# Regrouping loads and VectorE block transposes in place of transposing DMAs, and larger rings behind the spectral stage

**Profiler page.** One profiled execution on the slowest core, in us unless ns is written; L12 is line 12 of the kernel. 1 busy time (PEld: TensorE's weight loads), 2 busy tenths in 40 slices (PEclk: granted clock), 3 DMA queues, 4 the chain that ended last, 5 costly groups with the idle time before them and its releaser, 6 DMA issues.

```text
span 4236.4 us, 101207 instructions; the slowest of 8 cores (4218.1 to 4236.4 us)
## 1 busy us (share of the span) xinstructions
PE 3982.8 (94%) x34368; PEld 2355.6 (56%) x34368; DVE 2551.9 (60%) x4653; ACT 1950.2 (46%) x3935; POOL 325.7 (8%) x561
## 2 busy tenths in 40 slices
PE   5667579999999999999999999999999999999998
PEld 3444345555555555555555555555555555555554
DVE  5667436665665666666566666666665666666565
ACT  4445334444444444444444444444444444444443
POOL 2221100000000000000000000000000000000000
PEclk9899789999999999999999999999999999999999
DMA  8999844333333433433333333334333433433332
GB/s 223 256 250 296 219 107 94 89 82 89 94 83 83 95 89 83 88 94 83 83 95 89 86 87 94 87 80 94 89 85 86 97 88 80 92 89 86 85 82 59
DMA packets 561362, 456.50 MB, mean 108 GB/s; under 512 B 460384, under 2 KB 497440, under 8 KB 552224
## 3 DMA queue, kind: packets, MB, share of 16 engines
q1 hardware_dynamic: 516096, 337.47, 34.5%
q0 software_dynamic: 25904, 86.86, 7.1%
q10 hardware_dynamic: 18864, 25.70, 1.7%
HBM read 274.34 MB, written 93.59 MB: 87 GB/s over the span
## 4 chain that ended last, share of the span: by engine, by line
PE 88%; DMA 8%; issue 1%; DVE 1%; ACT 1%; POOL 0%; SPq 0%; ACTq 0%; DVEq 0%; POOLq 0%
PE ps L758 45%; PE ps L764 11%; PE ps L798 11%; PE ps L782 10%; PE ps L793 3%; PE ps L900 3%; DMA gd_p<-gs 2%; DMA gc<-gd_p 2%; PE ps L893 1%; PE ps L374 1%; DMA ym<-ym 1%; DMA rs<-c_rt 1%; PE ps L822 1%; DMA Wf<-w_in 1%; DMA ebs<-eb 0%
## 5 line engine op out<-in xcount | busy, mean ns | idle before, releaser
L758 PE MATMUL ps<-Win,hT 128*128 128x512 bf16 (+2 forms) x10240 | 2108.7, 353 | 1.7 <-ACT Pn L978 1.7
L758 PEld LDWEIGHTS ps<-Win,hT 128*128 128x128 bf16 x10240 | 978.0, 98 | 859.6 <-issue 5.9
L1018 DVE SCALAR_TENSOR_TENSOR tr<-tr,ps 128x512 f32<-128x512 f32 x512 | 352.5, 688 | 736.5 <-ACT tr L919 731.1
L919 ACT ACTIVATE tr<-ps 128x512 f32<-128x512 f32 x512 | 304.5, 595 | 532.2 <-PE ps L758 532.2
L764 PE MATMUL ps<-hT,Win 128*128 128x128 bf16 x8192 | 527.4, 221 | 11.2 <-ACT yn L442 11.2
L764 PEld LDWEIGHTS ps<-hT,Win 128*128 128x128 bf16 x8192 | 476.1, 99 | 42.2 <-issue 12.7
L798 PE MATMUL ps<-Wo,mT 128*128 128x512 bf16 x2048 | 488.4, 382 | 8.6 <-DMA mT<-mrg 7.5
L1018 DVE SCALAR_TENSOR_TENSOR ta<-ta,ps 128x512 f32<-128x512 f32 x256 | 176.1, 688 | 275.0 <-ACT ta L919 274.2
L798 PEld LDWEIGHTS ps<-Wo,mT 128*128 128x128 bf16 x2048 | 190.5, 98 | 229.1 <-issue 13.2
L919 ACT ACTIVATE ta<-ps 128x512 f32<-128x512 f32 x256 | 153.4, 599 | 354.1 <-PE ps L758 354.1
L966 ACT ACTIVATE Pn<-ps 128x512 bf16<-128x512 f32 x512 | 264.9, 605 | 78.8 <-PE ps L793 78.8
(11 more groups left out here) (114 smaller groups left out, 4420.5 us busy)
## 6 DMA issues: line engine op xcount, KB each, us to landing
xl<-xp SPq DMA_DIRECT2D x66, 512.0 KB, 3.8
x<-xp SPq DMA_DIRECT2D x32, 1024.0 KB, 13.7
x<-xs SPq DMA_DIRECT2D x32, 1024.0 KB, 14.1
yp<-xl POOLq DMA_DIRECT2D x64, 512.0 KB, 3.1
xe<-xs SPq DMA_DIRECT2D x64, 512.0 KB, 4.0
xl<-xs SPq DMA_DIRECT2D x64, 512.0 KB, 3.9
ys<-xl POOLq DMA_DIRECT2D x64, 512.0 KB, 3.1
xe<-xp SPq DMA_DIRECT2D x61, 512.0 KB, 4.0
```

What stands on the lines that cost most here:

```text
L758: mm = pe.matmul(bk[bank][:, 0:n_], lhsT=h[:, k, :], rhs=Win[k][:, col:col + n_], start=(k == 0), stop=(k == 7))
L919: act.activation(out=dst, in_=bk[BG[u % 2]], func=AF.Tanh, scale=0.5).then_inc(m_t, 1)
L1018: dve.scalar_tensor_tensor(out=dst, in0=dst, scalar=1.0, in1=bk[BY], op0=ALU.add, op1=ALU.mult).then_inc(m_m, 1)
```

**Old kernel.**

| what | us |
|---|---|
| time, median of 3 runs (lowest, highest) | 4620.06 (4242.86, 4796.72) |
| the profiled execution, its own time | 4237.94 |
| span of its slowest core | 4236.4 |
| TensorE busy (share of the span) | 3982.8 (94%) |
| VectorE, ScalarE, GpSimd busy | 2551.9, 1950.2, 325.7 |
| TensorE busy in 460 us of the span's start to 580: stretches 480-500, 500-520, 520-540, 540-560, 560-580 | 5.96, 10.62, 12.98, 4.65, 9.09 |
| share of the 16 DMA engines in use in the same stretches | 1.07, 0.62, 0.59, 0.59, 0.66 |
| median from issue to landing of the transposing DMAs: FT, abT, hT, mT | 2.3, 2.8, 3.1, 3.2 |
| landing of the loads of x in the main loop (512 KB) | 3.8 to 4.0 |
| TensorE's wait for the first weights, at the start | 25.1 |

**Task.**

```python
def hybrid_layer(x, mem, g_norm, w_in, rpb, g_mem, w_mem_kv, w_f_out, w_na_out, w_ca_out, w_out):
    h = rmsnorm(x, g_norm)                      # x * rsqrt(mean(x*x) + EPS) * g_norm, D_MODEL = 1024
    z = h @ w_in                                # (B, S, 5888)
    u_f, gate_f, qkv_na, gate_na, q_ca, gate_ca, g_merge = jnp.split(z, cuts, axis=-1)
    y_f = (fourier_mix(u_f) * jax.nn.silu(gate_f)) @ w_f_out      # Re(FFT2), width 384
    ...
    y_na = (o_na * jax.nn.silu(gate_na)) @ w_na_out               # width 384
    ...
    y_ca = (o_ca * jax.nn.silu(gate_ca)) @ w_ca_out               # width 256
    gm = jax.nn.sigmoid(g_merge).reshape(B, S, N_BRANCH, D)
    merged = gm[:, :, 0] * y_f + gm[:, :, 1] * y_na + gm[:, :, 2] * y_ca
    return x + merged @ w_out
# then a last rmsnorm with g_final; x_prompt (8, 8192, 1024), x_sample (16, 4096, 1024)
```

**Modification.**

- XN, AB (in two parts, 384 and 256 columns), FB and MG are no longer transposed by a DMA. AB, FB and MG are stored to DRAM, loaded again by four DMAs so that 32 tokens of four column quarters lie on 128 partitions (`regroup`), and transposed by VectorE in blocks of 32x32 (`block_transpose`). x is loaded in that regrouped form already (`sp_x4`), so XN needs no way through DRAM. The rows of the weights are reordered on the host to match (`_chunk_order`).
- The 1/rms of every token, which the spectral stage computes, is kept (SA) and brought into the regrouped order by two matmuls with the identity (`pe_rstd`); the main loop no longer squares x. The scaling of x runs in four pieces.
- Behind the spectral stage G has 4 buffers in place of 2, y 3 in place of 2, mirrored y 6 groups in place of 3, PSUM 3 pairs of banks in place of 2. The stores of y move from ScalarE's queue to GpSimd's. The 18 units lie in three steps in place of four.
- The Fourier gate is projected one tile earlier; the weights Wf1 are loaded ahead of the rest at the start, and x behind them.

```diff
-SCRATCH = 8192
-BASE = 8320
+SCRATCH = 4096
+BASE = 4224
...
+def _chunk_order(n):
+
+    k, q, j = np.meshgrid(np.arange(n // 128), np.arange(4), np.arange(32), indexing='ij')
+    return (q * (n // 4) + 32 * k + j).reshape(-1)
...
+        GCS = ring('gcs', [o_M + 35872, o_M, o_M + 4096, o_M + 8192], [128, 2, 2, 392], BF16)
+        YMS = at('yms', o_M + 59104, [128, 24, 196], BF16)
+        YNS = ring('yns', [o_M + 68512 + 1568 * i for i in range(3)], [128, 4, 196], BF16)
+
+        XP = ring('xp', [o_M, o_M + 4096, o_M + 8192, o_M + 39712], [128, 4, 256], F32)
+        MG2 = at('mrg2', o_M + 78688, [128, 4, 256], BF16)
+        ABN2 = at('abn2', o_T + 17408, [128, 4, 96], BF16)
+        ABC2 = at('abc2', o_T + 18176, [128, 4, 64], BF16)
...
-        TB = lambda J: (6, 7) if J < 17 or J % 2 == 0 else (0, 1)
+        TB = lambda J: (6, 7) if J < 17 else ((6, 7), (0, 1), (2, 5))[(J - 17) % 3]
...
-            pe.wait_ge(s_gc[J % 2], 16 * N_GC[J])
-            done = J if J <= 17 else J - 1
+            if J < 17:
+                pe.wait_ge(s_gc[J % 2], 16 * N_GC[J])
+                gc, done = GC[J % 2], J
+            else:
+                pe.wait_ge(s_gcs[(J - 17) % 4], 16 * N_GCS[J])
+                gc, done = GCS[(J - 17) % 4], max(17, J - 2)
             W(pe, t_ea, T_A[done])
...
+        def pe_rstd(pe, kind):
+            pe.wait_ge(r_rep, 2 * kind + 2)
+            pe.wait_ge(s_f1, 48)
+            if kind == 0:
+                pe.wait_ge(k_ed, 6)
+            else:
+                pe.wait_ge(a_ht, 2 * NTILE)
+            for h in range(2):
+                mm = pe.matmul(bk[(6, 3)[kind]][:, 128 * h:128 * h + 128], lhsT=REP[h], rhs=F1['m'], start=True, stop=True)
+            mm.then_inc(r_mm, 1)
 
...
+            if J < 17:
+                yn, ym, s_m, n_m = YN[J % 2], YM, lambda k: s_ym[k % 3], N_YM
+                W(en, s_yn[J % 2], 16 * (J // 2))
+            else:
+                yn, ym, s_m, n_m = YNS[(J - 17) % 3], YMS, lambda k: s_yms[(k - 17) % 6], N_YMS
...
+        def dve_repeat(dve, kind):
+
+            dve.wait_ge(a_rs, (32, NPAIR)[kind])
+            W(dve, r_mm, kind)
+            for h in range(2):
+                c0 = 70 * kind + 32 * h
+                dve.tensor_copy(out=REP[h].rearrange("p (q i) -> p q i", q=4), in_=SA[:, c0:c0 + 32].unsqueeze(1).broadcast_to([128, 4, 32])).then_inc(r_rep, 1)
+
+        def dve_rstd(dve, kind):
+            dve.wait_ge(r_mm, kind + 1)
+            dve.tensor_copy(out=RSA[:, 256 * kind:256 * kind + 256].rearrange("p (r h) -> p h r", h=2), in_=bk[(6, 3)[kind]][:, 0:256].rearrange("p (h r) -> p h r", h=2)).then_inc(r_ev, 1)
...
+            pool.dma_start(out=Wf1, in_=w_in[:, 0:384].rearrange("(k p) n -> p k n", p=128)).then_inc(s_wf1, 16)
             pool.dma_start(out=ident, in_=cst['ident'][:, :]).then_inc(s_id, 16)
             pool.dma_start(out=cs96, in_=cst['cs96'][:, :]).then_inc(s_id, 16)
-            pool.dma_start(out=Wf1, in_=w_in[:, 0:384].rearrange("(k p) n -> p k n", p=128)).then_inc(s_wf1, 16)
...
+        def sp_x4(sp, dst, f, loaded):
+            x4 = rows_of([xp, xs[0], xs[1]], f).rearrange("(a i) (q c) -> q i a c", a=4, q=4)
+            for q in range(4):
+                sp.dma_start(out=dst[32 * q:32 * q + 32], in_=x4[q]).then_inc(loaded, 16)
...
+                gc, s_g, last = GCS[(J - 17) % 4], s_gcs[(J - 17) % 4], J - 4 if J >= 21 else -1
+                if 18 <= J < 21:
+                    sp.wait_ge(m_xn, 4 * (J - 17))
...
+            sp.wait_ge(s_wf1, 16)
...
+        def regroup(sp, dst, via, landed):
+            v4 = via.rearrange("(a i) (q c) -> q i a c", a=4, q=4)
+            for q in range(4):
+                sp.dma_start(out=dst[32 * q:32 * q + 32], in_=v4[q]).then_inc(landed, 16)
+
+        def block_transpose(dve, dst, src, done):
+
+            dve.transpose(out=dst.rearrange("p k (a i) -> p a k i", a=4), in_=src.rearrange("p a (k j) -> p a k j", j=32)).then_inc(done, 1)
...
-        def act_square_x(act, f):
-            x, xn = (XP[f], XQ[f]) if f < 4 else (XE, XN)
-            if f < 4:
-                act.wait_ge(m_xp[f], 16)
-            else:
-                act.wait_ge(m_xe, 16 * (f - 3))
-                wait_ht(act, f - 1 if f > 4 else 0)
-                W(act, m_xn, f - 1)
-            act.activation(out=xn, in_=x, func=AF.Square, scale=1.0 / 32, accum_out=SS[f % 4]).then_inc(m_sq, 1)
...
-        def dve_eps_x(dve, f):
-            dve.wait_ge(m_sq, f + 1)
-            dve.tensor_scalar(out=SS[f % 4], in0=SS[f % 4], scalar1=EPS, scalar2=None, op0=ALU.add).then_inc(m_ep, 1)
-
-        def dve_xn_x(dve, f):
-            x, xn = (XP[f], XQ[f]) if f < 4 else (XE, XN)
-            dve.wait_ge(m_rs, f + 1)
-            dve.scalar_tensor_tensor(out=xn, in0=x, scalar=SS[f % 4], in1=gn_b, op0=ALU.mult, op1=ALU.mult).then_inc(m_xn, 1)
-
-        def dve_norm(dve, i, nh, bank, rd, th, dst, s_pv, s_gate, s_rd, s_nm, s_ab):
+        def dve_xn(dve, f):
+            x, xn = (XP[f], XQ[f]) if f < 4 else (XP[0], XN)
+            dve.wait_ge(*((m_xp[f], 64) if f < 4 else (m_xe, 64 * (f - 3))))
+            W(dve, m_ht, f if f >= 4 else 0)
+            for a in range(4):
+                dve.scalar_tensor_tensor(out=xn[:, 256 * a:256 * a + 256], in0=x[:, a, :], scalar=RSA[:, 4 * f + a:4 * f + a + 1], in1=gn_b, op0=ALU.mult, op1=ALU.mult).then_inc(m_xn, 1)
+
+        def dve_hT(dve, f):
+            dve.wait_ge(m_xn, 4 * f + 4)
+            W(dve, m_g, 6 * (f - 5) + 6)
...
+            dve_repeat(dve, 1)
+            dve_rstd(dve, 1)
+            dve.wait_ge(r_ev, 2)
             for f in range(4):
-                dve_eps_x(dve, f)
-            dve_xn_x(dve, 0)
-            dve_xn_x(dve, 1)
...
-                    dve_norm(dve, i, 4, BS[0][1], RDC, THC, AB[:, 384:640], m_pvc, m_gc, m_rdc, m_nmc, m_abc)
+                    dve_norm(dve, i, 4, BS[0][1], RDC, THC, AB[:, 384:640], m_pvc, m_gc, m_rdc, m_nmc, m_abc, m_caw)
                 dve_unit(dve, i, 1)
+                if A:
+                    dve.wait_ge(m_fm, 64 * (n + 1))
+                    W(dve, m_y, 6 * i + 2)
+                    block_transpose(dve, FT, FB2, m_ft)
+                if O:
+                    dve.wait_ge(m_mgm, 64 * i)
+                    W(dve, m_o, 2 * (i - 1))
+                    block_transpose(dve, MTP, MG2, m_mt)
+                if M:
+                    dve.wait_ge(m_nam, 64 * (i + 1))
+                    W(dve, m_y, 6 * (i - 1) + 4)
+                    block_transpose(dve, ABT[:, 0:3, :], ABN2, m_abt)
...
+            for J in range(17, NU):
+                y_store(pool, J)
+                if J in (26, 28, 30):
+                    w_, d_ = {26: (Wf, w_f), 28: (Wn, w_n), 30: (Wc, w_c)}[J]
...
-                    W(sp, m_o, 2 * (i - 1))
-                    sp.dma_start_transpose(out=MTP, in_=MG).then_inc(m_mt, 16)
-                if 4 <= f < NT_ALL:
-                    sp.wait_ge(m_xn, f + 1)
-                    W(sp, m_g, 6 * (f - 5) + 6)
-                    sp.dma_start_transpose(out=HT[f % 5], in_=XN).then_inc(m_ht, 16)
+                    W(sp, m_mgm, 64 * (i - 1))
+                    sp.dma_start(out=dmg[:, :], in_=MG).then_inc(m_mgw, 16)
+                if 0 <= i < NT_ALL:
+                    sp.wait_ge(m_abn, i + 1)
+                    W(sp, m_nam, 64 * i)
+                    sp.dma_start(out=dan[:, :], in_=AB[:, 0:384]).then_inc(m_naw, 16)
+                if i >= 1:
+                    sp.wait_ge(m_mgw, 16 * i)
+                    W(sp, m_mt, i - 1)
+                    regroup(sp, MG2, dmg, m_mgm)
+                if 0 <= i < NT_ALL:
+                    sp.wait_ge(m_naw, 16 * (i + 1))
+                    W(sp, m_abt, i)
+                    regroup(sp, ABN2, dan, m_nam)
+                if i == -1:
+                    for h in range(2):
+                        sp.wait_ge(t_pb[h], N_PB[h][NU - 1])
                 if 4 <= f + 1 < NT_ALL:
                     sp_xe(sp, f + 1)
                 if 0 <= i < NT_ALL:
-                    sp.wait_ge(m_abn, i + 1)
                     sp.wait_ge(m_abc, i + 1)
-                    W(sp, m_y, 6 * i)
-                    sp.dma_start_transpose(out=ABT, in_=AB).then_inc(m_abt, 16)
-                if i + 2 < NT_ALL and i + 2 >= 0:
...
+                    sp.wait_ge(m_caw, 16 * (i + 1))
+                    W(sp, m_abt2, i)
+                    regroup(sp, ABC2, dac, m_cam)
+                if 0 <= i + 2 < NT_ALL:
+                    sp.wait_ge(m_fx, i + 3)
+                    W(sp, m_fm, 64 * (i + 2))
+                    sp.dma_start(out=dfb[:, :], in_=FB).then_inc(m_fw, 16)
+                    sp.wait_ge(m_fw, 16 * (i + 3))
+                    W(sp, m_ft, i + 2)
+                    regroup(sp, FB2, dfb, m_fm)
...
+    wi[:, 384:] = wi[_chunk_order(D), 384:]
```

More of the change, by code:

```diff
@@ L123, in _k1s, with _group @@
     return list(range(4 * j, min(4 * j + 4, H)))
+def _group(J):
+    n, q = (3, J) if J < 17 else (6, J - 17)
+    return (n - 1 - q % n) * 4
```

(90 more changed lines are left out.)

175 lines of the change are left out of this document (82 added, 93 removed).

**Effect.** Slower: a run takes 1.9% more time than it did.

The changed kernel is slower: its comparable executions took 4318.52 to 4325.90 us against 4237.62 to 4242.86 us before, a ratio of 1.0194 with a 95% interval of 1.0164 to 1.0223. (The medians over all executions, 4324.21 and 4431.46 us, can't be set side by side, because in one of the four after and two of the four before a whole die ran at a lower clock; the ratio leaves these out.) The profiled execution took 4318.52 us, its slowest core 4317.0 us, against 4236.4 before.

A forecast was written before the change was run, and what follows sets the result against it. TensorE, always busy in the 128-tile loop, was taken as the bound. Saving 20 us in the passage and 5 at the start, losing 2 to 5 at the end, took 4237.94 to 4217 us; 8 in 10 between 4185 and 4335.

The forecast's parts named there:

- slower landings: In the main loop, DMA landings of 3.5 us instead of 2.3 would make the chain 1.5 us too long per tile: 4410 us.
- the two ends: Before and after the main loop: 20 us saved in the passage, 5 at the start, 2 to 5 us lost at the end.
- the step on the main loop: In the 128 tiles TensorE is always busy and its matmuls unchanged, so the change can't shorten them; the new chain just fits.
- The gain ahead of the loop: Passage from spectral stage to tiles, about 110 us: 20 us saved by more buffers; 5 more at the start, loading first weights earlier.
- The loss at the end: After the last tiles: 2 to 5 us lost, as the last transpose becomes store, load and transpose.
- the path to abT: In each tile, from the last attention-values matmul to their transpose: normalisation, store, issues, landing and VectorE transpose, 9.7 us.
- 10.1 us of other work: TensorE's other work per tile between the last attention-values matmul and the first needing their transpose; the new chain must fit within.
- The way to the other side: Strongest counter-case, in the main loop: landings of 3.5 us instead of 2.3, chain 1.5 us too long per tile, 4410 us.
- forecast to have room: VectorE in the main loop: 575.74 us of 940 busy; transposes add under 4 us a tile, while ScalarE's square goes.

**Why the prediction was wrong.**

The prediction was 4217 us, in a range of 4185 to 4335, with 0.66 for a change within 2%. The measured kernel takes 4318.52 to 4325.90 us: 1.94% slower, where half a per cent faster was forecast. The time lies inside the range, but the range was wide on that side for another reason (slower landings), so this is no merit of the working. What was said of the two ends held within a few us; the step on the main loop failed.

**The main cause.** In the main loop TensorE had been busy with hardly a gap; in the changed kernel it waits 72.4 us (87 waits in 128 tiles, slowest core) for abT, the transposed attention rows. These come late because SyncE issues its DMAs one after another, and between the merged rows becoming ready and their store stand a wait for the store of the Fourier rows and the issue of their four loads. Moving those four loads to a later place in SyncE's order (and the transpose that uses them along with them), with all work kept, brought the ratio from 1.0194 to 1.0018. Adding two small loads of 0.43 us each to the same queue, ahead of the attention rows' loads, cost 118.5 us more in the loop.

**The gain ahead of the loop** was forecast at 20 us in the passage from the spectral stage to the tiles, and 5 more at the start. Over the eight cores the last matmul of the spectral stage (the last that reads hs) starts 7 us earlier (448.1 us on average in place of 455.4), and from there to the first matmul with FT it is 101 us in place of 126, a gain of 25. Right in both. No run separates the larger rings from the other edits in the passage, so what part each has isn't shown. Loading the first weights ahead of the rest did not remove TensorE's wait at the start, it shortened it from 25.1 to 15.2 us, now for a small constant (cs) loaded behind them.

**The loss at the end** was forecast at 2 to 5 us and was 6.0 between the two slowest cores, 6.9 on average. TensorE's last wait for mT, the transposed merged rows, grew from 7.5 to 12.3 us, since a store, four issues, a landing and a transpose follow one another there.

**The main loop was taken as unchanged**, because the path to abT was summed to 9.7 us and TensorE has 10.1 us of other work meanwhile. This is the step that failed. The sum held only "if the merged rows' issues overlap the store's landing", the store being that of the attention rows; it took SyncE's queue as free when the merged rows were ready, and put the wait of their loads for their own store at nothing. (It was also written badly. Its terms with this overlap are 1.7 us for the normalisation, 2.8 for the store, four issues of 2.1 in all, a landing of 2.3 and a transpose of 0.5; these make 9.4. The 9.7 counts all eight issues, 4.2 us, and has 0.5 where the landing of 2.3 belongs. Without the overlap the same terms make 11.5 us, more than the 10.1.)

In a tile of the changed kernel, at 2000 to 2021 us of its profile, the attention's matmuls ended at 2009.92 us and abT was ready at 2020.70: 10.8 us. Term by term: the normalised rows were ready after 2.1 us (1.7 forecast); then 3.9 us passed until the first of their loads was issued (2.8); the four issues took 1.74 us (2.1); the landing 2.3 us (2.3); start and transpose 0.7 us (0.5). So 1.1 of the missing 1.4 us lie in the one term that depends on the queue. The merged rows were ready to be stored at 2009.62, but SyncE was waiting for the store of the Fourier rows and then issuing their loads; the merged rows' store left at 2011.85 and landed at 2013.9. Their four loads were issued from 2014.04 to 2015.78, by when the attention rows' store, issued at 2012.33, had about landed (1.9 us by its median): the overlap did not take place, and the attention rows' loads stood behind those four.

**The margin was the warning.** It was 0.4 us in a tile of 28.4. A loop of 128 tiles turns every 0.1 us above it into 12.8 us. The way to the other side was written down, as landings of 3.5 us in place of 2.3 and a time of 4410 us (1.5 us a tile too long; by the terms above, with two landings in the path, it would be 1.7). The landings were not the trouble: the medians are 2.4 us for the store of the merged rows, 1.9 for that of the attention rows, 1.8 to 2.0 for their loads. The place of the stall was right and its source was not.

The Trainium skill ("DMA: Bandwidth & Descriptors", section "Anatomy of one DMA", on DMAs that GpSimd issues) gives a fixed cost of about 2.0 us; the landings of 1.7 to 2.9 us that the small transfers of SyncE show here are near it. Its section "Issuing engines are not separate DMA queues" says that starting DMAs from several engines saves only the time of initiating them, "which is usually small relative to the DMA itself". In this trace that time is not small: four loads of 24 KB take 1.74 us to issue and each lands in 1.8 us, and it is the issue that holds up the next operand.

**VectorE** was forecast to have room, and for the most part it had: its load rose from 575.74 to 679.94 us in 940, and doing one 0.57 us transpose twice in each tile made the loop 9.5 us longer on average over the cores (0.3 to 17.1), of a possible 73.

**What is accounted for and what stays open.** On the slowest core the loop grew by 109.1 us. The wait for abT is 72.4 us of it, and the wait for the memory keys KmT, which stand at the end of the same queue, rose from 1.2 to 9.7 us, so 8.5. (It was 2.0 to 2.5 us on cores 4 to 7 with the Fourier rows' loads moved.) After a wait for abT the group of three matmuls takes 0.81 us in the chain, else 0.65, so 87 restarts make some 14 us more. And after the longest waits the granted clock fell to 0.50: behind one wait of 2.25 us for abT and behind the two for KmT (4.87 and 4.80 us). Worked out from the stretches of 2 us at these places (busy time times what the clock lacked to 1.00), that is an estimated 6 us more. Before, with no wait over 0.7 us there, the loop shows no such fall. That is 101 of 109 us; the rest isn't traced to a cause. With the Fourier rows' loads moved, the loop is still 26 to 38 us longer than before, with 18 to 26 us of waits for abT. That this remainder too is SyncE's queue is likely, since VectorE waits there for the loads of the attention rows as well (1.13 us in the tile at 2015 us), but no run took it away, so it isn't shown. It eats the gain ahead of the loop, and so the whole change comes out even in that form.

**What to carry to other kernels.**

Before replacing one DMA by a store and several loads, list the whole queue of the engine that issues them, with the waits in it, for one period of the loop, and mark when each operand becomes ready: an operand that isn't needed until the next period must not stand, with a wait for its own store, ahead of one that is needed now. An idle share says nothing here; SyncE idled 1254 us of the loop waiting for the next Fourier rows, and its order was still the cause of the stall. When a path that repeats 128 times fits by 0.4 us and only if two things overlap, price the case where they don't before forecasting no loss.

**What the runs showed of the hardware.**

- The issue of these loads on SyncE costs the same at different sizes: 0.43 us for 24 KB and 64 KB alike (1.74 us for four), 0.34 us for a store of 96 to 256 KB. A transposing DMA held the queue for 1.17 to 1.98 us. In the tiles looked at, the four of them took 5.7 us of the queue; the four groups of plain DMAs in their place took 7.3 us for loads of 16 to 64 KB (and beside them 2.5 us for x in its new form, where one load had taken 0.51) and 1.4 us for the stores. New besides are the waits for the stores, 214.5 and 142.7 us over the loop.
- A 32x32 block transpose of bf16 on VectorE takes 1.20 to 1.23 us for 1,024 columns, 0.57 for 384 and 0.44 for 256. That is near the 1.28 us of a scaling of 1,024 f32 columns. The same scaling in four pieces of 256 takes 1.67 us.
- Most short stalls left TensorE's granted clock at 1.00: the stretch from 1060 to 2000 us shows 1.00 with 20 us of waits in 940, and their price was the wait itself and about 0.16 us to fill again. But after a wait of 2.25 us and after those of 4.87 and 4.80 us the clock was at 0.50 (1.2 GHz) for some us. In stretches of 2 us behind them (bounds and length; busy us and instructions of TensorE's matmuls, its weight loads, VectorE, ScalarE and GpSimd; granted clock; share of the DMA engines; GB/s), and, last, the first group behind the wait of 2.25 us, which took 1.44 us where 0.81 is usual:

```profile
2254.00:2256.00 2.00, 2.00 (x6) 0.73 (x5) 1.47 (x3) 0.00 (x0) 0.00 (x0) 0.50 0.59 92
2420.00:2422.00 2.00, 2.00 (x28) 1.65 (x27) 0.20 (x1) 1.09 (x2) 0.00 (x0) 0.50 0.00 0
3364.00:3366.00 2.00, 2.00 (x24) 1.39 (x22) 0.57 (x2) 1.07 (x2) 0.00 (x0) 0.50 0.00 0
```

```profile
2252.88 1.44 PE L876 MATMUL ps<-Wn,abT 128*128 128x512 bf16 x3 [2.25 <-DVE abT L848]
```
